# Second block's mixers: plain fp32 products over h replaced by three rounded products of split weights and activations, with x kept in DRAM meanwhile

## The chip, the cores and the metric

One Trainium2 chip; the program runs on one of its cores. The metric is the device time of one execution in microseconds (us). The kernel before takes 1880.48 us, the median of 3 runs (1879.76 to 1881.38).

## The reference

Two transformer-like blocks run one after the other on 512 tokens of width 1024. The first has an S5 and a sparse-attention mixer and an FFN; the change doesn't touch its arithmetic. The second block (`second_block`) is the one concerned: from the normed and modulated activations h (512 latent tokens) and hc (256 context tokens) it computes, with one weight matrix `w_in`, the inputs of two recurrent mixers of 4 heads each (mLSTM and HGRN):

```python
    q = _to_heads(jax.nn.silu(pf[..., :W]), H) * (HG_HEAD_DIM ** -0.5)
    v = _to_heads(pf[..., 3 * W:4 * W], H)
    g = p[..., 4 * W:5 * W]
    for j in range(2):
        z = pf[..., (1 + j) * W:(2 + j) * W]
        lf = jnp.logaddexp(jnp.log(lbj), jnp.log1p(-lbj) + jax.nn.log_sigmoid(z))
        k = (1 - lbj) * jax.nn.sigmoid(-z)
```

and, for the mLSTM, q and k after a 3x3 depthwise convolution and a silu, v, an output gate and four rows of gate logits. Both mixers run forwards and backwards, the outputs are normed per head and gated, multiplied by `w_out` and added to x; a second norm and a convolutional FFN follow.

## The kernel before

All five engines have programs of their own, written out in order and tied by semaphores; nothing is scheduled for them. Activations lie transposed, 128 channels on the partitions, DT = 8 tiles of T = 512 tokens (C = 256 for the context). A product over h is therefore 8 matmuls of 128x128 weights against 128x512 activations, summed in one PSUM bank.

The second block's mixers are the stretch from about 940 to 1490 us. In it:

- SyncE loads the weights in chunks of 128x1024 (512 KB, two DMAs) into the four quarters of `ring` (`half_ring`, `chunk`); chunk n takes the place of chunk n - 4. The order is `MIX_CHUNKS`: four chunks Va (HGRN values), zf0, zb0 (decays forwards and backwards of head 0), q0, four chunks Vb (mLSTM values), mlq0, mlk0, and then for each head i: zf, zb, q of head i+1, g of head i, mlq, mlk of head i+1, mo of head i. In the last round the products with `w_out` (A0 to A3) stand in place of the next head's.
- TensorE multiplies them in plain fp32: `project` (a 128-column weight slice, with hT of 512 or hcT of 256 columns) and `mixer_values` (128 tokens as weights against 512 columns of weights as the moving side). Between the projections stand the mixer's own products, in eleven units per head: `unit` n in the order `ORDER` (L1576, L1580, L1586), `hg_outputs`, `ml_scores`, `ml_outputs`, flips.
- Each unit needs two exponentials made by a chain: GpSimd subtracts sums (`differences`, L1042 to L1045), ScalarE exponentiates (`exps`), VectorE multiplies (`decayed`), TensorE computes (`unit`), VectorE puts it in its place (`assemble`). Three buffers go round, so the chain runs up to three units ahead.
- ScalarE also takes most projections out of PSUM: `value_copy`, `decay_gates`, `context_gates`, `silu`, `ml_copy`, and makes the mLSTM's weights (`ml_weights`, 12 exponentials). VectorE also does `decay_rates`, `decay_sums`, `ml_gaps`, `ml_convolve`, `ml_probs`, `ml_divide`, `tails`, `heads_out`, `out_add`.
- A table of PSUM banks (`mixer_tiles`) says which bank each result uses. Projections alternate between banks 3 and 4 ("dense"), so one waits until the result two before it has been read out.

Rounded (fp32r) products are already used in both FFNs and in the first block: a number is split in a rounded part (hi, by ScalarE) and the rest (lo, by VectorE or GpSimd), and hi*hi + lo*hi + hi*lo is summed.

## Time and profile before

| | us |
|---|---|
| median of 3 runs | 1880.48 |
| profiled execution | 1881.37 |
| its span | 1879.4 |
| TensorE busy | 1774.0 (94%) |
| VectorE busy | 1125.4 (60%) |
| ScalarE busy | 694.4 (37%) |
| GpSimd busy | 453.1 (24%) |
| granted TensorE clock, mean | 0.976 |

The span is what the profiler's records cover; 2.0 us of the execution lie around it. A busy share is an average over the whole span. On TensorE a record's duration includes the time in which a product drains, so in a stream of them the distance from one start to the next says what one costs, not its duration. A plain fp32 matmul leaves two records, a rounded one leaves one: x16 is one projection of 8 fp32 matmuls, x24 one of 8 triples.

### The profile page before, as it was taken

Reading aid. Unit: us, or ns where it says so; the run is one execution under the profiler, and the core shown is the slowest. Engines: PE = TensorE matmul, PEld = TensorE weight load, DVE = VectorE, ACT = ScalarE, POOL = GpSimd, SP = SyncE. Lnnn points to the kernel's source line nnn. Section 1 sums busy time; section 2 is a strip of 40 time slices with the busy share of each in tenths; the row PEclk is TensorE's granted clock in tenths of the full one; section 3 lists DMA queues with packets and bytes.
Section 4 is the critical chain, followed back from the end, with each engine's and each line's share of the span. In section 5 each row is a group of like instructions: output and inputs, shape, how many; then the busy total and the mean of one; then the engine's idle time right before and its main releaser. Section 6 shows DMA issues by size and latency. Waiting matters only on the chain.

```text
span 1879.4 us, 20624 instructions
## 1 busy us (share of the span) xinstructions
PE 1774.0 (94%) x7237; PEld 1252.8 (67%) x7237; DVE 1125.4 (60%) x2141; ACT 694.4 (37%) x1132; POOL 453.1 (24%) x444
## 2 busy tenths in 40 slices
PE   7998898999989999999999999989898899999996
PEld 3446654588867888888735455656555488888885
DVE  5967653344447755775633076656574587777776
ACT  3154556433443311332232162626260433333224
POOL 2732200030020100110001022222221066656552
PEclk9998799999999999999999999999999999999999
DMA  5254200143333553454203221202110323332311
GB/s 148 68 116 123 72 7 1 37 133 89 104 108 135 184 173 134 167 179 146 89 2 90 56 66 36 56 24 57 33 45 23 101 81 121 112 91 82 120 46 45
DMA packets 184812, 164.43 MB, mean 87 GB/s; under 512 B 17559, under 2 KB 168787, under 8 KB 184715
## 3 DMA queue, kind: packets, MB, share of 16 engines
q1 hardware_dynamic: 172363, 123.99, 21.7%
q0 software_dynamic: 11808, 39.29, 6.9%
q8 instruction: 46, 0.75, 0.2%
q14 instruction: 35, 0.29, 0.0%
q10 hardware_dynamic: 560, 0.12, 0.0%
HBM read 153.73 MB, written 4.21 MB: 84 GB/s over the span
## 4 chain that ended last, share of the span: by engine, by line
PE 77%; DVE 12%; issue 5%; ACT 3%; DMA 1%; POOL 1%; POOLq 0%; DVEq 0%; SPq 0%; ACTq 0%
PE bank L1425 27%; PE bank L1774 18%; PE bank L1535 10%; PE bank L1549 4%; DVE arena L2498 2%; PE bank L1662 2%; PE bank L1378 2%; PE bank L1364 2%; PE bank L1654 2%; PE bank L1218 2%; PE bank L1320 1%; DVE arena L3230 1%; PE bank L1613 1%; PE bank L1119 1%; DMA ring<-in_w_in 1%
## 5 line engine op out<-in xcount | busy, mean ns | idle before, releaser
L3368 DVE SCALAR_TENSOR_TENSOR arena<-bank,ffn_taps,arena 128x441 f32<-128x441 f32 (+2 forms) x352 | 220.4, 688 | 79.3 <-ACT arena L2458 79.3
L1535 PE MATMUL bank<-hT,ring 128*128 128x512 f32 x448 | 200.2, 602 | 6.4 <-DVE arena L3273 6.4
L2869 DVE TENSOR_TENSOR w_lo<-ring,w_hi 128x2048 fp32r<-128x2048 f32 x52 | 119.2, 2292 | 117.5 <-ACT w_hi L2059 113.7
L1425 PE MATMUL bank<-h_lo,w_hi 128*128 128x512 f32 x448 | 176.4, 394 | 3.2 <-DVE w_lo L2869 1.8
L2059 ACT CAST w_hi<-ring 128x2048 fp32r<-128x2048 f32 x52 | 99.1, 1906 | 176.9 <-PE bank L1425 176.4
L1425 PE MATMUL bank<-hT_hi,w_hi 128*128 128x512 f32 x384 | 153.5, 400 | 6.6 <-DVE h_lo L2955 5.9
L1535 PEld LDWEIGHTS bank<-hT,ring 128*128 128x128 f32 x448 | 85.1, 193 | 106.5 <-issue 99.2
L1076 POOL TENSOR_TENSOR w_lo<-ring,w_hi 128x2048 fp32r<-128x2048 f32 x21 | 99.6, 4744 | 170.4 <-ACT w_hi L2431 170.4
L1425 PE MATMUL bank<-act_hi,w_hi 128*128 128x512 f32 x352 | 137.9, 392 | 0.2
L1425 PE MATMUL bank<-act_lo,w_hi 128*128 128x512 f32 x352 | 131.8, 389 | 0.0
L1774 PE MATMUL bank<-hT_hi,w_hi 128*128 128x512 f32 x336 | 130.9, 390 | 1.0 <-POOL w_lo L1076 1.0
L1774 PE MATMUL bank<-hT_hi,w_lo 128*128 128x512 f32 x336 | 130.8, 389 | 0.0
L1774 PE MATMUL bank<-h_lo,w_hi 128*128 128x512 f32 x336 | 130.8, 389 | 0.0
L999 POOL DMA_DIRECT2D arena<-in_w_mod x48 | 36.0, 750 | 327.2 <-DVE rstd L2983 323.7
L2983 DVE SCALAR_TENSOR_TENSOR rstd<-arena,silu_c,rstd 128x256 f32<-128x256 f32 x224 | 101.4, 482 | 4.3
L1425 PE MATMUL bank<-hT_hi,w_lo 128*128 128x512 f32 x256 | 101.3, 396 | 0.0
L1425 PE MATMUL bank<-act_hi,w_lo 128*128 128x512 f32 x256 | 99.7, 390 | 0.0
L1425 PEld LDWEIGHTS bank<-h_lo,w_hi 128*128 128x128 f32 x448 | 85.3, 190 | 20.5 <-issue 3.5
L1425 PEld LDWEIGHTS bank<-hT_hi,w_hi 128*128 128x128 f32 x384 | 73.1, 190 | 24.4 <-issue 6.7
L1425 PEld LDWEIGHTS bank<-act_hi,w_hi 128*128 128x128 f32 x352 | 66.1, 188 | 13.8 <-issue 0.4
L1425 PEld LDWEIGHTS bank<-act_lo,w_hi 128*128 128x128 f32 x352 | 66.1, 188 | 13.5
L1774 PE MATMUL bank<-act_hi 128*128 128x512 f32 x176 | 69.3, 394 | 5.8 <-DVE xT L3353 5.0
(494 smaller groups left out, 3575.7 us busy)
## 6 DMA issues: line engine op xcount, KB each, us to landing
ring<-in_w_up SPq DMA_DIRECT2D x76, 512.0 KB, 4.5
arena<-in_w_mod POOLq DMA_DIRECT2D x48, 512.0 KB, 4.2
ring<-in_w_in SPq DMA_DIRECT2D x72, 256.0 KB, 3.1
ring<-in_w_down SPq DMA_DIRECT2D x32, 512.0 KB, 4.1
ring<-in_w_in SPq DMA_DIRECT2D x30, 512.0 KB, 4.0
arena<-in_w_down SPq DMA_DIRECT2D x22, 512.0 KB, 4.4
ring<-in_w_out SPq DMA_DIRECT2D x8, 512.0 KB, 3.8
ring<-in_w_out SPq DMA_DIRECT2D x16, 256.0 KB, 2.9
```

Of the source, the lines that this page charges most:

```text
L1076: pool.tensor_tensor(w_lo[:, j % 2, :], ring[:, j % 2, :], value(w_hi[:, j % 2, :]), ALU.subtract)\
L1218: ins = pe.matmul(acc[t % BANKS][:], w[:, k, m * P:(m + 1) * P], hT[:, k, :], start=k == 0, stop=k == DT - 1)
L1364: ins = pe.matmul(o[:, 0:T - b * P], kk[:, m, g, b * P:(b + 1) * P], q_ext[g][:, h % HPG, b * P:], start=True, stop=True)
L1378: ins = pe.matmul(o[:, b * P:], v_cols(m, b, h), probT[:, s % 4, 0:T - b * P], start=False, stop=h % 2 == 1 and j == PARTS - 1)
L1425: ins = pe.matmul(out, u[:, n % SLOTS, cols], v[:, k, :], start=start and k == w[0][0] and m == 0, stop=stop and k == w[-1][0] and m == 2)
L1535: ins = pe.matmul(o, w[:, k, :], src[:, k, 0:n], start=k == 0, stop=k == DT - 1)
L1549: ins = pe.matmul(o[:], src, w, start=k == 0, stop=k == DT - 1)
L1774: ins = pe.matmul(out, u[:, at:at + P], v[:, k, :], start=n == 0 and m == 0, stop=n == len(tiles) - 1 and m == 2)
L2059: sc.copy(w_hi[:, n % SLOTS, :], ring[:, n % SLOTS, :]).then_inc(hi_ready, 1)
L2869: ve.tensor_tensor(w_lo[:, n % SLOTS, :], ring[:, n % SLOTS, :], value(w_hi[:, n % SLOTS, :]), ALU.subtract)\
L2983: ins = ve.scalar_tensor_tensor(total, w, by, total, ALU.mult, ALU.add)
L3368: return ve.scalar_tensor_tensor(o[:, ys, xs], x[:, yt, xt], ffn_taps[:, at:at + 1], o[:, ys, xs], ALU.mult, ALU.add)
```

## The change

For every product over h or hc in the mixers (except the HGRN values of the context and the context's gate rows, which stay fp32):

- activations: ScalarE writes the rounded h into `hT_hi` (L2333 in the new program), VectorE the rest into `m_lo`; the same for the context (`hc_hi`, `hc_lo`). `m_lo` lies where x was. So x is stored to DRAM (`x_scr`, two DMAs of 1 MB) before, and VectorE waits for both; near the end of the third head round it is loaded back (2 MB) into places that are free by then (`x_back`), and `out_add` takes it from there.
- weights: 36 chunks are split. ScalarE copies each to its rounded part (`mix_high`, one cast of 128x1024), VectorE subtracts (`mix_low`, 128x1024) and puts the rest over the raw chunk. The first 15, up to zb1, have four places of their own for the high part (`early_hi`); later ones put it in the ring, which leaves two places, in turn, for a chunk: it is loaded when the one two before it is done.
- the gate weights `w_mgate` are split by GpSimd, padded to 128 columns.
- order: the context part of zf and zb now follows each of them directly, and mlc (the context part of mlk) stands inside mlk (`decay_last`, `ml_keys`); of zb and mlk the high products come first, then the context's, then the low ones. The gate rows of the context come ahead of those of the latents. Head 1's context decays move from head 0's round to before it.

```diff
-    for m in range(2):
+    for m in (1, 0):
         tile("dense", "gr", m)
...
+EARLY = CHUNK_AT["zb1"] + 1
+OUT_RAW = {"A0": 1, "A1": 2, "A2": 1, "A3": 2, "B0": 1, "B1": 0, "B2": 2, "B3": 3}
+
+
+def chunk_places():
+
+    raw, high, pairs = [], [], 0
+    for n, name in enumerate(MIX_CHUNKS):
+        if name in OUT_RAW:
+            raw.append(OUT_RAW[name])
+            high.append(None)
+        elif n < EARLY:
+            raw.append(n % WEIGHTS)
+            high.append(None)
+        else:
+            x = 0 if name in (f"g{MH - 1}", f"mo{MH - 1}") else pairs % 2
+            raw.append((0, 1)[x])
+            high.append((3, 2)[x])
+            pairs += 1
+    return raw, high
+
+
+CHUNK_RAW, CHUNK_HIGH = chunk_places()
...
+        hc_lo_c, = parts(hc_lo_c=(2, C))
...
+        m_lo, = parts(m_lo=(DT, T))
...
+        def high_of(name):
+
+            n = CHUNK_AT[name]
+            return early_hi[:, n % WEIGHTS] if n < EARLY else ring_r[:, CHUNK_HIGH[n]]
+
+        def low_of(name):
+
+            return ring_r[:, CHUNK_RAW[CHUNK_AT[name]]]
...
+                slot = CHUNK_RAW[n]
+                if name == "B1":
+                    finished(sp, "mo", MH - 1)
+                elif occupant(n) is not None:
+                    sp.wait_ge(chunk_used, started(MIX_CHUNKS[occupant(n) + 1]))
                 else:
                     sp.wait_ge(split_ready, SPLITS1 - SLOTS + slot // 2 + 1)
...
+            for h in range(2):
+                for c in range(4 * h, 4 * h + 4):
+                    copied(sp, T0["down1_1"] + c)
+                sp.dma_start(x_scr[:, 4 * h:4 * h + 4], xT[:, 4 * h:4 * h + 4]).then_inc(stored, 16)
...
+                    finished(sp, "mlk", MH - 1)
+                    sp.dma_start(area(HC_AT, 4, T), x_scr[:, 0:4]).then_inc(x_in, 16)
+                    sp.wait_ge(kq_ready, UNITS * (MH - 1))
+                    sp.dma_start(hg_k[:, 0].rearrange("p d n -> p (d n)"), x_scr[:, 4:7].rearrange("p k n -> p (k n)")).then_inc(x_in, 16)
+                    sp.dma_start(hg_q[:, 0, :], x_scr[:, 7]).then_inc(x_in, 16)
...
+            step.mark(pool.memset(value(w_mg_hi[:]), 0.0))
+            step(pool.memset(value(w_mg_lo[:]), 0.0))
+            step(pool.tensor_copy(w_mg_hi[:, :, 0:4 * MH], w_mgate[:]))
+            pool.tensor_tensor(w_mg_lo[:, :, 0:4 * MH], w_mgate[:], value(w_mg_hi[:, :, 0:4 * MH]), ALU.subtract)\
+                .then_inc(mgate_split, 1)
...
+            def splits(name, k):
+
+                w_ = [x(name).rearrange("p (k n) -> p k n", k=k) for x in (high_of, low_of)]
+                return w_, SPLITS1 + SPLIT_AT[name] + 1
+
+            def project(o, name, i, src, n=T, first=True):
+
+                (hi, lo), ready = splits(f"{name}{i}", DT)
+                pe.wait_ge(hi_ready, ready)
                 for k in range(DT):
-                    ins = pe.matmul(o, w[:, k, :], src[:, k, 0:n], start=k == 0, stop=k == DT - 1)
-                    if first and k == 0:
-                        ins.then_inc(chunk_used, 1)
+                    for v in range(2):
+                        ins = pe.matmul(o, hi[:, k, :], src[v][k][:, 0:n], start=k + v == 0, stop=False)
+                        if first and k + v == 0:
+                            ins.then_inc(chunk_used, 1)
+                pe.wait_ge(split_ready, ready)
+                for k in range(DT):
+                    ins = pe.matmul(o, lo[:, k, :], src[0][k][:, 0:n], start=False, stop=k == DT - 1)
                 return ins
 
...
+            def mixer_values(m, blocks_):
+
+                name = ("Va", "Vb")[m]
+                o = [begin("v", m, b) for b in blocks_]
+                last = blocks_[-1] == ST - 1
+                two = [splits(f"{name}{k}", 2) for k in range(4)]
+
+                def lows(k):
+
+                    (hi, lo), ready = two[k // 2]
+                    pe.wait_ge(split_ready, ready)
+                    for n, b in enumerate(blocks_):
+                        ins = pe.matmul(o[n][:], tokens(b, k, 0), lo[:, k % 2, :], start=False, stop=k == DT - 1)
+                        if k == DT - 1:
+                            end(ins)
+
...
             def decay_in(i, d):
 
                 name = ("zf", "zb")[d]
-                end(project(begin(name, i)[:], f"{name}{i}", hT, first=d == 0))
-
-            def decay_context(i):
-
-                o = begin("zc", i)
-                for d in range(2):
-                    ins = project(o[:, d * C:(d + 1) * C], f"{('zf', 'zb')[d]}{i}", hcT, C, first=d == 1)
+                end(project(begin(name, i)[:], name, i, lat))
+
+            def decay_context(i, d):
+
+                o = begin("zc", i) if d == 0 else mixed("zc", i)
+                return project(o[:, d * C:(d + 1) * C], ("zf", "zb")[d], i, con, C, first=False)
+
+            def decay_last(i):
+
+                o = begin("zb", i)
+                (hi, lo), ready = splits(f"zb{i}", DT)
+                pe.wait_ge(hi_ready, ready)
+                for k in range(DT):
+                    for v in range(2):
+                        ins = pe.matmul(o[:], hi[:, k, :], lat[v][k], start=k + v == 0, stop=False)
+                        if k + v == 0:
+                            ins.then_inc(chunk_used, 1)
+                end(decay_context(i, 1))
+                for k in range(DT):
+                    ins = pe.matmul(o[:], lo[:, k, :], lat[0][k], start=False, stop=k == DT - 1)
+                end(ins)
+
+            def ml_keys(i):
+
+                (hi, lo), ready = splits(f"mlk{i}", DT)
...
-            mixer_values(0, 0)
+            plain_values(0)
             pe.wait_ge(rstd_ready, 4)
-            mixer_values(0, 1)
+            plain_values(1)
+            o = begin("gr", 1)
+            for k in range(DT):
+                ins = pe.matmul(o[0:4 * MH, 0:C], w_mgate[:, k, :], xcT[:, k, :], start=k == 0, stop=k == DT - 1)
+            end(ins)
+            o = begin("gr", 0)
+            pe.wait_ge(mgate_split, 1)
             pe.wait_ge(h_ready, 4 * DT)
...
             for b in range(CT, ST):
-                mixer_values(0, b)
+                mixer_values(0, [b])
             decay_in(0, 0)
-            decay_in(0, 1)
-            decay_context(0)
-            end(project(begin("q", 0)[:], "q0", hT))
-            for b in range(ST):
-                mixer_values(1, b)
+            pe.wait_ge(h_ready, 5 * DT)
+            decay_context(0, 0)
+            decay_last(0)
+            end(project(begin("q", 0)[:], "q", 0, lat))
+            mixer_values(1, list(range(CT)))
+            for b in range(CT, ST):
+                mixer_values(1, [b])
 
...
+            def mix_high(name):
+
+                sc.copy(high_of(name), chunk_in(sc, name)).then_inc(hi_ready, 1)
 
             sc.wait_ge(mod_ready, 1)
-            shifted(hT, 0, 0, 0)
+            for c in range(DT):
+                sc.wait_ge(h_scaled, c + 1)
+                sc.activation(hT_hi[:, c, :], h_mix[:, c, :], ACT.Identity, bias=mod[:, c, 0:1]).then_inc(h_hi_ready, 1)
+            for k in range(4):
+                mix_high(f"Va{k}")
+            sc.wait_ge(h_ready, 3 * DT)
+            for c in range(DT):
+                sc.copy(hc_hi[:, c, :], xcT[:, c, :]).then_inc(h_hi_ready, 1)
...
-            for b in range(CT + 1, ST):
+            for b in range(CT + 1, ST - 1):
                 value_copy(0, b)
+            mix_high("zf0")
+            value_copy(0, ST - 1)
+            mix_high("zb0")
+            mix_high("q0")
             decay_gates(0)
             context_gates(0)
             silu(hg_q[:, 0, :], "q", 0)
+            for k in range(4):
+                mix_high(f"Vb{k}")
             decay_logs(0)
             for b in range(2):
                 value_copy(1, b)
             exps(0)
-            for b in range(2, 4):
-                value_copy(1, b)
+            value_copy(1, 2)
+            value_copy(1, 3)
             exps(1)
-            for b in range(4, ST):
-                value_copy(1, b)
+            value_copy(1, 4)
+            mix_high("mlq0")
+            value_copy(1, 5)
+            mix_high("mlk0")
...
                     if n == 3:
                         ml_weights(i)
+                        mix_high(f"g{i}")
...
                         for x in (qc, kc2):
                             sc.activation(x, x, ACT.Silu).then_inc(qk_ready, 1)
+                        if more:
+                            mix_high(f"mlq{i + 1}")
                         silu(hg_g[:, i, :], "g", i)
...
-            scaled(hT, xT, 0, rstd[:])
+            scaled(h_mix, xT, 0, rstd[:])
+            ve.wait_ge(stored, 32)
+            for c in range(DT):
+                ve.wait_ge(h_hi_ready, DT + c + 1)
+                ve.scalar_tensor_tensor(m_lo[:, c, :], h_mix[:, c, :], mod[:, c, 0:1], value(hT_hi[:, c, :]), ALU.add, ALU.subtract)\
+                  .then_inc(h_ready, 1)
+
+            def mix_low(name):
+
+                ve.wait_ge(hi_ready, SPLITS1 + SPLIT_AT[name] + 1)
+                ve.tensor_tensor(low_of(name), half_ring[CHUNK_RAW[CHUNK_AT[name]]], value(high_of(name)), ALU.subtract)\
+                  .then_inc(split_ready, 1)
+
+            finished(ve, "v", 0, 1)
+            for k in range(4):
+                mix_low(f"Va{k}")
+            for c in range(DT):
+                ve.wait_ge(h_hi_ready, 2 * DT + c + 1)
+                ve.tensor_tensor(hc_lo[c], xcT[:, c, :], value(hc_hi[:, c, :]), ALU.subtract).then_inc(h_ready, 1)
...
-                if name == "B":
+                if name == "A":
+                    ve.wait_ge(x_in, 16 * (TT + 3))
+                else:
                     read(ve, "A", t)
-                read_by(ve.scalar_tensor_tensor(xT[:, t, :], mixed(name, t)[:], mod[:, 2 * DT + t, 0:1], xT[:, t, :],
-                                                ALU.mult, ALU.add), name, t)
-
+                read_by(ve.scalar_tensor_tensor(x_back[t] if name == "A" else xT[:, t, :], mixed(name, t)[:],
+                                                mod[:, 2 * DT + t, 0:1], x_back[t], ALU.mult, ALU.add), name, t)
+
+            for name in ("zf0", "zb0", "q0"):
+                mix_low(name)
             decay_rates(0)
+            for k in range(4):
+                mix_low(f"Vb{k}")
             decay_sums(0)
             decayed(0)
+            for name in ("mlq0", "mlk0", "zf1", "zb1"):
+                mix_low(name)
...
+                    if n == 1 and i and more:
+                        mix_low(f"zb{i + 1}")
+                    if n in (2, 5, 6) and more:
+                        mix_low(f"{('q', 'mlq', 'mlk')[(2, 5, 6).index(n)]}{i + 1}")
+                    if n in (4, 8):
+                        mix_low(f"{('g', 'mo')[n // 8]}{i}")
...
+                    if n == 10 and i + 2 < MH:
+                        mix_low(f"zf{i + 2}")
...
```

What stands in a row, at three places. TensorE at the start of the stretch, behind the context's HGRN values (L1549, now L1643): the gate rows, before

```order
L1549 MATMUL bank<-ring,arena 128x512 [waits up_in1] x2
L1685 MATMUL bank<-hT,w_mgate 16x512 [waits acc_out3,h_ready]
L1685 MATMUL bank<-hT,w_mgate 16x512 x7
L1685 MATMUL bank<-arena,w_mgate 16x256 [waits bank_out4]
L1685 MATMUL bank<-arena,w_mgate 16x256 x7
L1549 MATMUL bank<-ring,hT 128x512 [waits chunk_loaded0,acc_out3]
```

and now

```order
L1643 MATMUL bank<-ring,arena 128x512 [waits up_in1] x2
L1834 MATMUL bank<-arena,w_mgate 16x256 [waits acc_out3]
L1834 MATMUL bank<-arena,w_mgate 16x256 x7
L1841 MATMUL bank<-hT_hi,w_mg_hi 128x512 [waits h_ready,mgate_split,bank_out4]
L1841 MATMUL bank<-m_lo,w_mg_hi 128x512
L1841 MATMUL bank<-hT_hi,w_mg_lo 128x512
```

The context's gate rows have come first and have bank 3 (`acc_out3`: the HGRN values of context block 0 must have been read out of it); those of the latents have become triples.

ScalarE in head round 1, at the end of `ml_weights` (L2336, now L2494), followed by the twelve exponentials of the CONTEXT unit (L2256, L2255), before

```order
L2336 ACTIVATE arena<-arena 128x384 [waits gap_ready]
L2336 ACTIVATE arena<-arena 128x128 [waits gap_ready]
L2336 ACTIVATE arena<-arena 128x512 [waits gap_ready]
L2256 ACTIVATE dist<-arena 128x128 [waits acc_full,sums_ready]
L2256 ACTIVATE dist<-arena 128x128
L2255 ACTIVATE dist<-arena 128x128
```

and now

```order
L2494 ACTIVATE arena<-arena 128x384 [waits gap_ready]
L2494 ACTIVATE arena<-arena 128x128 [waits gap_ready]
L2494 ACTIVATE arena<-arena 128x512 [waits gap_ready]
L2328 CAST ring_r<-ring 128x1024 [waits chunk_loaded0]
L2414 ACTIVATE dist<-arena 128x128 [waits acc_full,sums_ready]
L2414 ACTIVATE dist<-arena 128x128
```

The cast of the g chunk has come between them.

ScalarE a little later in the same round: the copies of the HALVES unit (L2299, now L2457), silu of q, silu of the convolved q and k (L2401, now L2574), silu of g and a table load, before

```order
L2299 COPY arena<-bank 128x512 [waits acc_full] x2
L2221 ACT_TABLE_LOAD
L2221 ACTIVATE arena<-bank 128x512 [waits acc_full]
L2401 ACTIVATE arena<-arena 128x512 [waits qk_conv]
L2401 ACTIVATE arena<-arena 128x768
L2221 ACTIVATE arena<-bank 128x512 [waits acc_full]
L2324 ACT_TABLE_LOAD
```

and now

```order
L2457 COPY arena<-bank 128x512 [waits acc_full] x2
L2379 ACT_TABLE_LOAD
L2379 ACTIVATE arena<-bank 128x512 [waits acc_full]
L2574 ACTIVATE arena<-arena 128x512 [waits qk_conv]
L2574 ACTIVATE arena<-arena 128x768
L2328 CAST ring_r<-ring 128x1024 [waits up_in0]
L2379 ACTIVATE arena<-bank 128x512 [waits acc_full]
L2482 ACT_TABLE_LOAD
```

The cast of the next head's mlq chunk stands ahead of the silu of g.

## Rows read from the trace of the kernel before

**Rows 1.** The page: busy time by engine, and the chain's shares.
```profile
PE 1774.0 (94%) x7237; PEld 1252.8 (67%) x7237; DVE 1125.4 (60%) x2141; ACT 694.4 (37%) x1132; POOL 453.1 (24%) x444
...
PE 77%; DVE 12%; issue 5%; ACT 3%; DMA 1%; POOL 1%; POOLq 0%; DVEq 0%; SPq 0%; ACTq 0%
```

**Rows 2.** One head round: PE, PEld, DVE, ACT, POOL busy (x); clock, DMA share, GB/s.
```profile
1205.84:1302.69 96.85, 92.07 (x390) 58.20 (x388) 58.66 (x141) 42.02 (x100) 24.15 (x38) 1.00 0.17 44
```

**Rows 3.** Groups by form: busy, mean ns of one, idle before and its releaser.
```profile
L1535 PE MATMUL bank<-hT,ring 128*128 128x512 f32 x448 | 200.2, 602 | 6.4 <-DVE arena L3273 6.4
...
L1269 PE MATMUL bank<-arena 128*128 128x64 f32 x64 | 7.3, 275 | 0.0
...
L2869 DVE TENSOR_TENSOR w_lo<-ring,w_hi 128x2048 fp32r<-128x2048 f32 x52 | 119.2, 2292 | 117.5 <-ACT w_hi L2059 113.7
...
L2059 ACT CAST w_hi<-ring 128x2048 fp32r<-128x2048 f32 x52 | 99.1, 1906 | 176.9 <-PE bank L1425 176.4
```

**Rows 4.** Timeline, PE, head round 1: start, duration, what [idle before <-releaser].
```profile
1206.73 7.03 PE L1535 MATMUL bank<-hT,ring 128*128 128x512 f32 x16
1213.60 1.06 PE L1576 MATMUL bank<-root,sq 128*128 128x128 f32 x8
...
1287.19 7.07 PE L1535 MATMUL bank<-arena,ring 128*128 128x256 f32 x32
1294.10 1.89 PE L1580 MATMUL bank<-root,sq 128*128 128x256 f32 x8
```

**Rows 5.** Timeline, PE: rounded products at the start of the second FFN.
```profile
1496.59 0.63 PE L1797 MATMUL bank<-hT_hi,w_lo 128*128 128x512 f32 x1
1497.02 0.63 PE L1797 MATMUL bank<-hT_hi,w_hi 128*128 128x512 f32 x1
...
1504.78 3.79 PE L1804 MATMUL bank<-h_lo,w_hi 128*128 128x512 f32 x16
```

**Rows 6.** Timeline, PE: its waits inside the head rounds.
```profile
1237.74 1.98 PE L1637 MATMUL bank<-arena 128*128 128x512 f32 x4 [1.59 <-DVE arena L3230]
...
1248.24 7.13 PE L1535 MATMUL bank<-hT,ring 128*128 128x512 f32 x16 [2.16 <-DVE arena L3273]
...
1345.08 8.83 PE L1535 MATMUL bank<-hT,ring 128*128 128x512 f32 x16 [2.16 <-DVE arena L3273]
...
1382.67 5.40 PE L1662 MATMUL bank<-arena,ring 128*128 128x512 f32 x8 [3.22 <-DVE xT L3284]
```

**Rows 7.** Timeline, the start of the mixers, VectorE, ScalarE and TensorE.
```profile
936.46 0.06 DVE L2937 MEMSET tick<- 128x1 f32 x1 [0.16 <-DVE xT L3019]
...
943.97 5.30 ACT L2176 ACTIVATE hT<-hT,mod 128x512 f32<-128x512 f32 x8 [0.88 <-DVE hT L3054]
...
955.23 7.04 PE L1685 MATMUL bank<-hT,w_mgate 128*16 128x512 f32 x16
...
992.26 2.67 DVE L3093 MEMSET arena<- 128x3128 f32 x1 [0.60 <-issue]
```

**Rows 8.** Timeline, ACT, in a head round.
```profile
1297.88 5.05 ACT L2336 ACTIVATE arena<-arena 128x512 f32<-128x512 f32 x12
1302.83 0.68 ACT L2256 ACTIVATE sq<-arena 128x128 f32<-128x128 f32 x2
...
1307.20 1.28 ACT L2221 ACT_TABLE_LOAD   x1
...
1308.99 1.35 ACT L2401 ACTIVATE arena<-arena 128x512 f32<-128x512 f32 x2
```

**Rows 9.** Timeline, DVE: the mLSTM's gaps in head round 0.
```profile
1096.96 4.13 DVE L3221 TENSOR_SCALAR arena<-arena 128x512 f32<-128x512 f32 x6
```

**Rows 10.** Timeline, POOL: two of the four subtractions for one unit.
```profile
1226.83 0.61 POOL L1042 TENSOR_TENSOR dist<-arena 128x256 f32<-128x256 f32 x1 [8.65 <-PE bank L1586]
1227.40 1.79 POOL L1043 TENSOR_TENSOR dist<-arena 128x256 f32<-128x256 f32 x1
```

**Rows 11.** The page: DMA issues, KB each, median us to landing.
```profile
ring<-in_w_in SPq DMA_DIRECT2D x72, 256.0 KB, 3.1
```

More of the change, by code:

```diff
@@ L148, in mixer_tiles @@
     tile("dense", "cols")
-    for name in ("mlq", "mlk", "mlc"):
+    for name in ("mlq", "mlc", "mlk"):
         tile("dense", name, 0)
-    tile("dense", "zf", 1)
-    tile("dense", "zb", 1)
+    decays(1)
     for i in range(MH):
@@ L169, in mixer_tiles @@
                 tile("dense", *("g", i))
+            if n == 6 and more:
+                tile("dense", "mlc", i + 1)
             if n in (5, 6):
@@ L174, in mixer_tiles @@
                     tile("ml", "s", i, 2 * (n - 5) + k)
-            if n == 7 and more:
-                tile("dense", "mlc", i + 1)
             if n == 7 and not more:
@@ L1738, in _ @@
                             ml_scores(i, s)
-                    if n == 7 and more:
-                        end(project(begin("mlc", i + 1)[:, 0:C], f"mlk{i + 1}", hcT, C, first=False))
                     if n == 7 and not more:
```

191 lines of the change are left out of this document (120 added, 71 removed).

## The prediction, made before the changed kernel had run

> **What bounds the kernel now.** I read the page first: TensorE is busy for 94% of the span, and 77% of the chain that ended last is its work [rows 1]. An average over the span says little about the mixers, so I then took one head round by itself: 96.85 us, TensorE busy 92.07, VectorE 58.66, ScalarE 42.02, GpSimd 24.15 [rows 2]. The reader is to see that TensorE sets the pace there, with some 4.8 us of waits, and that VectorE and ScalarE have room on average but not without end. Then the groups by form: the changed line L1535 alone has 448 records of 128x512 [rows 3], two to a product, so 224 products or 28 projections. Last the timelines, for what one projection costs from start to start, for where TensorE waits, and for what ScalarE does in a round one piece after another.
>
> **What one product costs.** A plain projection starts at 1206.73 and the unit behind it at 1213.60: 6.87 us, 0.859 us a product [rows 4]. A rounded product of 512 columns costs (3.79 - 0.39)/15 = 0.227 us (the 0.39 is one record's own duration; L1804, sixteen in a row [rows 5]), so a triple 0.680 and a projection 24 x 0.227 = 5.44 us. Gain: 1.43 us for each group of 8 products with 512 columns. By the FP8 and Floating Point Precision page of the Trainium skill, "TensorE Precision Notes", true FP32 takes four passes through the array; three passes would then be 0.644 us, and the 39 groups below would give 11 us more. The trace shows 0.680, and I go by it.
>
> Groups of 512 columns: 28 projections, 4 latent blocks of HGRN values, 6 blocks of mLSTM values, the latents' gate rows: 39 x 1.43 = 55.8 us.
>
> With 256 columns the trace has no rounded product. Plain ones: two groups in 1294.10 - 1287.19 = 6.91 us, 3.45 each [rows 4]. A rounded one can't be dearer than one of 512 columns, 0.227 us, and hardly cheaper than half of that, 0.113. A record of 64 columns costs 7.3/64 = 0.114 us though it has little to stream [rows 3], which I take as the pace of loading weights. It is the nearest row, so I take 0.115: a group of 24 costs 2.76 us, a gain of 0.69. There are 12 (two for each head's decays, one for its mlc): 8.3 us; at the upper bound 24 x 0.227 = 5.45, a loss of 2.0 each, 24 us in all.
>
> Sum of TensorE's work removed: **64.1 us**. If nothing became late, 1881.4 - 64 = 1817. The rest is what becomes late.
>
> **What is added elsewhere.** 36 casts on ScalarE: half of 1906 ns [rows 3], about 1.0 us each. 36 subtractions on VectorE: half of 2292 ns and some fixed part, 1.2 us. In a full round that is 7 of each: ScalarE 42 + 7 = 49, VectorE 58.7 + 8.4 = 67, out of some 88 us. They fit on average; what counts is where they stand in rows that are worked off in order.
>
> **Start of the mixers.** ScalarE ends the casts of h at 943.97 + 5.30 = 949.3 [rows 7]. Four casts of Va (4.0), eight casts of hc with 256 columns (0.3 each, between a 128-column one, 0.34 with its fixed part [rows 8], and half of 0.63; 2.4), a table load of 1.28 and two small ones (0.3) now stand ahead of the copy (0.6) that frees bank 3 for the context's gate rows: 957.9. TensorE is there at 955.2 [rows 7]: it waits 2.6 us. ScalarE then reads the two gate results in the old order, latents first, so the next values tile waits another 1.0. zf0's chunk lands and is cast 0.9 late: it is loaded while the last values tile runs, two DMAs at 3.1 us [rows 11], about 4 with the second, plus the cast. VectorE's mix_low of zf0 stands behind the gate rows' scans and the memset that ends at 992.26 + 2.67 = 994.9 [rows 7]; with the 0.5 by which those scans come later it ends at 996.6. TensorE wants it at 955.2 + 2.6 + 3.45 + 5.44 + 1.0 (values begin, 967.7) + 4 x 5.44 + 0.9 + 16 x 0.227 (zf0's high products) = 994.0: 2.5 to wait. The casts of Vb stand behind the silu of q0, which needs q0 finished: 0.6 + 1.0 = 1.6 us. Together **8.6 us**.
>
> The store of x: x is complete at 936.46 [rows 7]. I have no row for 1 MB; between one 256 KB DMA (3.1) and four of them one after another (12.4) it lands at 940 to 949. VectorE wants it at about 948.5, and m_lo, finished 5.4 us later, is wanted at 961. Cost nothing, at worst nothing still; it would cost from some 19 us on. The reload (2 MB) has a whole third of a round before the first out_add.
>
> **Head round 0.** The context decays that stood between unit 2 and the HALVES unit are gone from there. This unit's exponentials are multiplied by VectorE behind assemble(1) (0.6) and the first half of the gaps, 4.13 [rows 9], then 1.8 of its own: ready 6.3 us after unit 1, while TensorE has one unit, 0.9, to do. Wait **5.4**. Next g0: ScalarE's row from the decay gates to the cast of g is longer than TensorE's work up to g0, **3.7** by the same count as below, as it begins later here. Then mlq **2.1**. Together 11.2.
>
> **Head rounds 1 and 2.** Count from the end of zb (0). ScalarE: zb's two sigmoids 1.1, o_sig 0.5, context gates 1.2, table load 1.28, exps(5) 1.15, ml_weights 4.95 (1297.88 to 1302.83 [rows 8]), cast of g 1.0, hops 0.2: 11.4. TensorE: unit 2 0.9, HALVES 1.7, q 5.44, unit 4 0.9: 9.0. It waits 2.4. From there ScalarE: exps(6), two copies, up to the table load at 1307.20, 4.4; load 1.3; silu q 0.5; silus of q and k 1.3 [rows 8]; cast of mlq 1.0: 8.5. TensorE: g 5.44, unit 0.9: 6.3. It waits 2.2. So 4.6 us a round, 9.2 in the two. TensorE's old waits (1.59, 2.16 [rows 6]) hang on VectorE's answer to its own results and stay: moving mlc away takes nothing from them, as TensorE then has unit 8 sooner and VectorE answers sooner. A round gains 7 x 1.43 + 3 x 0.69 - 4.6 = 7.5 us. VectorE's heaviest place, the convolution before the next round, gets mix_low of zf (1.2) added, but TensorE's cover there grows by the context part of zf; it doesn't decide. Round 3 gains its two projections, 2.9; its A products stay plain.
>
> **The clock.** Rounded products start 0.43 apart at 1496.59 and 1497.02 instead of 0.227: the lower level, 1.2 GHz, behind a wait of 4.35 us of TensorE. The same cost a plain projection 8.83 against 7.13 behind the wait at 1345.08, and eight records 5.40 against some 3.4 behind that at 1382.67, but nothing behind the equal one at 1248.24 [rows 5, 6]. So a group of waits costs 0 or about 1.9 us. The change adds about six such groups; I take half, less what the next wait swallows: **5 us**, between 0 and 12.
>
> **Sum.** 64.1 - 8.6 - 11.2 - 9.2 - 5 = 30.1. From 1881.4 this is 1851.3 for a profiled execution (span 1849.3); the median of the runs lies 0.9 below the profiled execution: **1850.5 us**.
>
> **Rivals.**
> - *More is kept.* The ScalarE rows are shorter than I add up, or the new waits don't lower the clock. For it: ScalarE has 40% free even so. Against: the waits come out of the order, not the load. With half of the 29 us and no clock loss: 64.1 - 14.5 = 50, **1831**; range to 1820.
> - *GpSimd is held up.* One of its subtractions took 1.79 us where its like take 0.61, beside a product on VectorE with two operands from SBUF [rows 10]. mix_low is such an operation, and seven a round stand near subtractions that feed exps. If two a round hit the path at 1.2 us, with one unit made late by the same in the answer, 4 rounds x 2.4 = 10 us go: **1861**, to 1868. The SBUF — State Buffer page of the Trainium skill, "SBUF: two separate sides", has it as a rule: a VectorE instruction with two SBUF inputs and a GpSimd one that reads SBUF exclude each other for the whole instruction. The one row agrees; most of its neighbours had no delay.
> - *256 columns cost as much as 512.* 12 x (5.44 - 2.76) = 32 us: **1882**, no change. Against: a plain product halves exactly, 3.45 against 6.87.
> - *The clock stays low (slower).* Place: g, mlq and mo of the rounds, each behind a wait. At 0.43 a product a projection costs 10.3 instead of 5.44, 4.8 more. From 30/4.8, some 6 such projections, the gain is gone; with all eleven (g and mo four times, mlq three) it is 53 less the 5 counted: 1850.5 + 48 = **1898**. For it: three of four waits shown had some loss. Against: the loss shown there was 1.7 to 2 us, and then the clock was back.
>
> **How the numbers follow.** Chances: forecast 0.57 (its own range 1841 to 1860), more kept 0.15, GpSimd 0.16, 256 columns 0.05, clock 0.07. A difference under 0.2% (3.8 us) can't be told from none: same is 1876.7 to 1884.2. The 256-column case lies in it or just above: same 0.04, with the clock case slower 0.08, faster 0.88. The range 1832 to 1868 holds the forecast, the GpSimd case and half of the case that keeps more.
>
> **What would show it.** Right: rounded projections 5.4 us from start to start; 256-column groups at 2.8; TensorE waiting some 2 us for hi parts (ScalarE, L2328) ahead of g and mlq in rounds 0 to 2, 5 us ahead of round 0's HALVES unit for VectorE, 2 to 3 at the context's gate rows and at zf0's low part; a full round of about 89 us; x's store and reload waited for by nobody. Wrong: if the 256-column products start 0.2 us apart, if waits of several us stand elsewhere (mo, mlk, the A products behind the reload), or if the granted clock in the rounds falls clearly below 1.00.

## The result, and the profile after

The changed kernel takes **1872.08 us** (median of 5 runs, 1869.16 to 1874.66), the kernel before 1880.48 (1879.68 to 1881.38): a ratio of 0.9956, 95% interval 0.9942 to 0.9971. It is 8.4 us faster; 30 were forecast, and 1872.08 lies above the range's upper end of 1868. The direction was right, the size was not.

The page of the changed kernel, the lines that answer to [rows 1]:
```profile
PE 1733.9 (93%) x7645; PEld 1321.3 (71%) x7645; DVE 1176.7 (63%) x2193; ACT 730.2 (39%) x1176; POOL 461.1 (25%) x448
...
PE 71%; DVE 14%; ACT 8%; issue 4%; DMA 1%; POOL 1%; POOLq 0%; DVEq 0%; SPq 0%; ACTq 0%
```
TensorE is busy for 40 us less (1774.0 before), yet its span is only 7.5 us shorter (1879.4 to 1871.9), and 2.4 of those lie ahead of the mixers: x is complete at 934.1 instead of 936.46. That point lies anywhere between 933.5 and 936.9 in the kernels run here, though the experiments' edits all stand behind it. So in the profiled executions the mixers gained about 5 us. The shares of VectorE and ScalarE in the chain rose by 2 and 5 points: what was saved is now spent waiting.

From unit 0 of head round 1 to that of round 2, and on to that of round 3: PE, PEld, DVE, ACT, POOL busy (x); clock, DMA share, GB/s. Before:
```profile
1168.57:1265.41 96.84, 92.06 (x390) 58.20 (x389) 58.67 (x142) 42.02 (x99) 24.16 (x38) 1.00 0.17 44
1265.41:1363.95 98.54, 93.77 (x390) 58.80 (x389) 58.67 (x142) 42.01 (x99) 24.16 (x38) 0.98 0.15 43
```
and in the changed kernel:
```profile
1157.61:1257.83 100.22, 86.62 (x471) 72.53 (x470) 66.98 (x149) 48.49 (x106) 25.26 (x38) 0.93 0.16 43
1257.83:1356.07 98.24, 84.47 (x471) 70.82 (x470) 66.85 (x150) 47.54 (x105) 24.20 (x38) 0.95 0.23 70
```
Round 1, which took 96.84, now takes 100.22, and round 2 gained only 0.3. VectorE and ScalarE have the load that was forecast (67 and 48 to 49 us). In round 1 TensorE's idle time grew from 4.8 to 13.6 us, and its clock fell from 1.00 to 0.93.

What TensorE waited for in the mixers of the changed kernel, the largest rows that bear on the forecast (in total, times, longest):
```profile
PE bank L1620 <- DVE arena L3452: 12.8, 2, 6.4
PE bank L1620 <- ACT ring_r L2328: 7.1, 6, 2.5
PE bank L1620 <- DVE arena L3471: 7.1, 3, 2.8
PE bank L1789 <- DVE arena L3428: 7.0, 4, 2.2
PE bank L1732 <- DVE root L3383: 6.2, 1, 6.2
```
Rows three and four were there before (6.4 and 7.0). Row two holds the casts ahead of g and mlq, row five HALVES of round 0; both were forecast. Row one was not. It is the largest, and it stands at one place of each of rounds 1 and 2. TensorE and then VectorE there, in the changed kernel (start, duration, what):
```profile
1162.17 1.97 PE L1625 MATMUL bank<-hT_hi,ring_r 128*128 128x512 f32 x8
1170.52 0.58 PE L1620 MATMUL bank<-hc_hi,ring_r 128*128 128x256 f32 x1 [6.38 <-DVE arena L3452]
1170.90 0.42 PE L1620 MATMUL bank<-hc_lo_a,ring_r 128*128 128x256 f32 x1
1171.12 0.42 PE L1620 MATMUL bank<-hc_hi,ring_r 128*128 128x256 f32 x1
...
1156.83 10.58 DVE L3340 SCALAR_TENSOR_TENSOR arena<-arena,vec 128x441 f32<-128x441 f32 x18
...
1170.11 0.61 DVE L3452 SCALAR_TENSOR_TENSOR arena<-bank,arena 128x128 f32<-128x128 f32 x2
```
Moving `decay_context` of zf from behind unit 2 to right behind zf's latent part makes TensorE ask for a bank of the "ml" pair some 15 us sooner in the round (6.5 instead of 21.8 us from unit 0). The third mLSTM answer is still in it. VectorE divides that answer (L3452) only behind the 12 us convolution, which ends at 1167.4. The division comes at much the same distance from the answer as before; before, nobody wanted the bank so soon:
```profile
1166.62 10.57 DVE L3142 SCALAR_TENSOR_TENSOR arena<-arena,vec 128x441 f32<-128x441 f32 x18
...
1179.91 0.61 DVE L3254 SCALAR_TENSOR_TENSOR arena<-bank,arena 128x128 f32<-128x128 f32 x2
...
1190.34 7.07 PE L1535 MATMUL bank<-arena,ring 128*128 128x256 f32 x32
```
These are rows of the kernel before: convolution, division, and TensorE's first write into that bank, 9.8 us after the division.

The other number to read in these rows is the pace behind the wait: products of 256 columns 0.21 apart, where undisturbed ones in the same trace stand 0.12 apart:
```profile
1005.26 0.28 PE L1620 MATMUL bank<-hc_hi,early_hi 128*128 128x256 f32 x1
1005.38 0.28 PE L1620 MATMUL bank<-hc_lo_b,early_hi 128*128 128x256 f32 x1
```

**Where the 64.1 us went,** in the mixers (936.46 to 1496.03 before, 934.10 to 1488.83 after). TensorE's listed waits there add up to 28.0 us before and 65.2 after: 37.2 more. Products behind waits that run at the lower clock: the stretched groups, against the same groups undisturbed, come to about 16 us more than before, an estimate (zf0's low part 3.39 for 1.82; round 0's HALVES and q1 2.6; both context groups 4.4; g in rounds 1 and 2 3.2; the rest near mo, the first values of Vb and round 3). A rounded projection costs 5.57 instead of 5.44, and a context group 2.83 instead of 2.76: 39 x 0.13 + 12 x 0.07 = 5.9. Together 64.1 - 37.2 - 16 - 5.9 = 5.0, against 559.57 - 554.73 = 4.8 measured. The 16 is the softest of these terms.

### The profile page after: what moved, and what is told of

Read it like the earlier page. It is cut to its first block, busy times and chain, and to the rows that moved or that the text cites. A ratio compares the mean times of both kernels' runs of the same rounds, so it can differ in the third digit from the quotient of the medians.

```text
span 1871.9 us, 21559 instructions
## 1 busy us (share of the span) xinstructions
PE 1733.9 (93%) x7645; PEld 1321.3 (71%) x7645; DVE 1176.7 (63%) x2193; ACT 730.2 (39%) x1176; POOL 461.1 (25%) x448
## 4 chain that ended last, share of the span: by engine, by line
PE 71%; DVE 14%; ACT 8%; issue 4%; DMA 1%; POOL 1%; POOLq 0%; DVEq 0%; SPq 0%; ACTq 0%
PE bank L1509 27%; PE bank L1928 18%; PE bank L1620 3%; DVE arena L2678 2%; PE bank L1302 2%; PE bank L1814 2%; DVE arena L3340 2%; PE bank L1669 2%; PE bank L1462 2%; PE bank L1448 2%; PE bank L1625 1%; PE bank L1404 1%; PE bank L1806 1%; DVE arena L3428 1%; PE bank L1660 1%
## 5 line engine op out<-in xcount | busy, mean ns | idle before, releaser
L2638 ACT ACTIVATE arena<-bank,ffn_taps 128x512 f32<-128x512 f32 x44 | 30.1, 686 | 119.7 <-PE bank L1928 113.4
L1509 PE MATMUL bank<-h_lo,w_lo 128*128 128x512 f32 x192 | 74.7, 389 | 0.0
```

What stands on the lines that cost most here:

```text
L1509: ins = pe.matmul(out, u[:, n % SLOTS, cols], v[:, k, :], start=start and k == w[0][0] and m == 0, stop=stop and k == w[-1][0] and m == 2)
```

## The experiments

All times are medians; each was timed beside the kernel before, which gave 1880.4 to 1880.9. "After" is the changed kernel, 1872.1.

**1. The context part of zf later.**
```diff
 if n == 0 and i:
     if more:
         decay_in(i + 1, 0)
-        decay_context(i + 1, 0)
     else:
         out_first(0)
     hg_outputs(i - 1)
 if n == 1 and more and i:
+    decay_context(i + 1, 0)
     decay_last(i + 1)
...
```


> Edit to the changed kernel: TensorE does the context part of zf (8x3 products of 256 columns) behind the HGRN outputs and unit 1, just ahead of zb, instead of right behind zf's latent part. Nothing else moves. Theory A (a bank wait and its clock): in rounds 1 and 2 TensorE waited 6.38 us each for VectorE's L3452, which frees the bank that this part writes and stands behind the 12 us convolution; behind the wait 16+8 products took 5.3 instead of 2.8 us. Moved, it arrives at about 1170.4 in the old times, when the bank is free (1170.7): the wait falls below 0.5, the products run at 2.8, and 8.8 us a round go, 17 in all: 1855. Theory B (VectorE is the limit at this place, whatever TensorE does first): unit 1 or the outputs take over the wait, and the time stays within 4 us of 1872.

Measured 1854.3 us (ratio to the kernel before 0.9842 to 0.9875), 17.8 less than after: theory A to the microsecond. Its TensorE at that place:
```profile
1166.61 5.52 PE L1765 MATMUL bank<-arena 128*128 128x128 f32 x48
1171.96 1.06 PE L1728 MATMUL bank<-root,sq 128*128 128x128 f32 x8
1173.13 0.39 PE L1620 MATMUL bank<-hc_hi,ring_r 128*128 128x256 f32 x1
1173.36 0.28 PE L1620 MATMUL bank<-hc_lo_a,ring_r 128*128 128x256 f32 x1
```
The outputs and unit 1 come first, neither waits, and the context part follows with no wait. This one misplaced call cost 18 of the missing 22 us. In the profiled executions the mixers are 17.0 us shorter than after's (537.7 for 554.7), which is the 12.8 of waiting and the 4.4 by which the two context groups had been slow.

**2. The same bank freed sooner.** The other end of the same wait.
```diff
-if n == 0 and i:
-    ml_divide(i - 1, 1)
...
 if n == 10 and more:
+    ml_divide(i, 1)
     ml_convolve(i + 1)
```


> Edit to the changed kernel: VectorE divides the second pair of mLSTM answers ahead of the next round's convolution, not behind it. TensorE's order stays. Theory A: the bank is free some 3 us after the last answer (at 1160.3 instead of 1170.7), so the 6.38 us wait and the slow products behind it go; the convolution ends 5 us later and unit 1's factors with it (1173.9 where TensorE is at 1172.3), a wait of 1.6 and some clock: 6.5 us a round are left, 13 in all: 1859. Theory B (VectorE is the limit here): what is gained at the bank is lost at unit 1 and 2 and at silu of q and k: within 4 us of 1872.

1861.7 us, 10.4 less than after. The bank wait is gone; the later convolution (it starts at 1162.41 here) hands a part back:
```profile
PE bank L1728 <- DVE root L3383: 5.9, 2, 5.4
```
That is 0.50 at round 1's unit 1 (round 2 has 0.52 in a row of its own), and 5.39 at unit 1 of round 3, where TensorE has 8.8 instead of 13.7 us of work between units 0 and 1. Theory A's mechanism, with a price at a place it had not named. Both ends of the wait have now been moved, and each removes it, so it is this bank and this division.

**3. More work in the wait.** TensorE does zf's latent part twice.
```diff
-decay_in(i + 1, 0)
+o = begin("zf", i + 1)
+project(o[:], "zf", i + 1, lat, first=False)
+end(project(o[:], "zf", i + 1, lat))
 decay_context(i + 1, 0)
```


> Edit to the changed kernel: in rounds 1 and 2 TensorE computes zf's latent part twice into the same bank (24 more products of 512 columns a round, 5.44 us of work; the second pass overwrites the first, the result is the same). Theory A (the clock falls because TensorE stood still): the added work fills 5.4 of the 6.38 us wait, the wait is 1 us, the products behind it run at full clock, 2.8 instead of 5.3 us: 2.4 us a round less in spite of more work, 1867. Theory B (the lower clock behind the wait has nothing to do with the standing still): the added work hides in the wait and nothing else changes, 1872. Theory C (the wait isn't at a fixed time but follows the work): 5.4 a round more, 1883.

1865.2 us (1862.0 to 1871.0): 10.9 us more work for TensorE, and 6.9 us less time than after. TensorE of this kernel at the place:
```profile
1169.82 0.39 PE L1620 MATMUL bank<-hc_hi,ring_r 128*128 128x256 f32 x1 [0.92 <-DVE arena L3454]
1170.04 0.28 PE L1620 MATMUL bank<-hc_lo_a,ring_r 128*128 128x256 f32 x1
1170.16 0.28 PE L1620 MATMUL bank<-hc_hi,ring_r 128*128 128x256 f32 x1
...
1171.80 1.10 PE L1625 MATMUL bank<-hc_hi,ring_r 128*128 128x256 f32 x8
```
Behind the waits of 0.92 and 0.96 that are left in rounds 1 and 2, the products run at full pace. So the slow ones come from TensorE having stood still, and 4 to 5 us of after's time are that alone. The gain is 2 us more than theory A asked; the four executions lie 9 us apart, and no row says where these 2 come from.

**4. The casts earlier in ScalarE's row.** g's cast stands behind 4 of ml_weights' 12 exponentials, mlq's ahead of the HALVES copies.
```diff
 for n in range(2 * ST):
+    if n == 4:
+        mix_high(f"g{i}")
...
     ml_weights(i)
-    mix_high(f"g{i}")
 if n == 4:
+    if more:
+        mix_high(f"mlq{i + 1}")
     weights(i, HALVES, a_half[:, 0:2], a_half[:, 2:4])
...
         sc.activation(x, x, ACT.Silu).then_inc(qk_ready, 1)
-    if more:
-        mix_high(f"mlq{i + 1}")
     silu(hg_g[:, i, :], "g", i)
```


> Edit to the changed kernel: on ScalarE the cast of g stands behind the first 4 of the 12 exponentials of the mLSTM weights instead of behind all 12, and the cast of mlq ahead of the two copies of the HALVES unit instead of behind the silus. Theory A (the casts' place in ScalarE's row makes TensorE wait ahead of g and mlq, and the clock falls behind it): waits of 2.28 and 2.49 ahead of g in rounds 1 and 2, 1.80 ahead of mlq in round 0, and 1.6 us of clock behind each go: some 8 to 11 us, 1862. Theory B (the transfer is what comes last: g's piece is asked for only when q's first product has started, and lands 3 to 4 us later): more than 1 us of each wait stays, 1868 to 1872.

1869.9 us, 2.2 less than after (the intervals of the ratios overlap, 0.9933 to 0.9966 and 0.9942 to 0.9971). The time is in theory B's range, and the difference can't be told from none, but neither theory holds as written. The wait ahead of g is gone, so the piece of g is there in time (against B), but others stand in its stead:
```profile
PE bank L1620 <- ACT arena L2379: 3.7, 3, 1.2
...
PE bank L1728 <- ACT arena L2457: 3.1, 2, 1.6
```
They are for ScalarE's copies of HALVES and its silu of q, which frees the bank of mlq. ScalarE's row between zb and mlq is too long as a whole. Experiment 7 takes work out of it.

**5. The start of the mixers.** ScalarE's `value_copy(0, 0)` and `(0, 1)` ahead of the eight casts of hc; VectorE's memset of `sums` behind the low parts of zf0, zb0, q0.
```diff
-sc.wait_ge(h_ready, 3 * DT)
-for c in range(DT):
-    sc.copy(hc_hi[:, c, :], xcT[:, c, :]).then_inc(h_hi_ready, 1)
...
 for b in range(CT):
     value_copy(0, b)
+sc.wait_ge(h_ready, 3 * DT)
+for c in range(DT):
+    sc.copy(hc_hi[:, c, :], xcT[:, c, :]).then_inc(h_hi_ready, 1)
...
-step.mark(ve.memset(sums[:], 0.0))
...
     mix_low(name)
+step.mark(ve.memset(sums[:], 0.0))
 decay_rates(0)
```


> Edit to the changed kernel, start of the mixers alone: ScalarE copies the two plain value tiles out of their banks ahead of its eight casts of hc (instead of behind them and a table load), and VectorE's 2.67 us memset of the sums stands behind the low parts of zf0, zb0 and q0 instead of ahead of them. Theory A (order on ScalarE and VectorE): the waits of 2.25 us ahead of the context's gate rows and of 1.75 ahead of zf0's low part go, and the 1.6 us that zf0's eight low products took too much behind it: 4 to 5.5 us, 1867. Theory B (these waits only hand the time on, to the next values tile, to zb0 or to Vb): within 2 us of 1872.

1864.8 us, 7.3 less: theory A, with somewhat more than it asked. Neither the wait for the gate rows' bank (2.25 before the edit) nor the one for zf0's low part (1.75) is left among TensorE's.

**6. Round 1's zb into round 0** (on top of experiment 1).
```diff
 decay_in(1, 0)
-decay_context(1, 0)
-decay_last(1)
...
-if n == 1 and more and i:
+if n == 1 and more:
     decay_context(i + 1, 0)
     decay_last(i + 1)
...
```
zb1's high part moves from early_hi to ring_r for this, and the slots of later pieces are mirrored.

> Edit to the first experiment's kernel (context part of zf later; 1854.3 us): TensorE also does round 1's context decays and zb (8.2 + 2.8 us) behind unit 1 of head round 0 instead of ahead of round 0, with zb1's high part in the ring. Theory A: HALVES of round 0 waited 6.22 us because the chain unit 0, GpSimd's differences, ScalarE's exponentials, VectorE's product takes some 7 to 9 us, and only two units (1.8 us) stood in between; with 8.2 us and more of work there it is ready. The wait and some 2.6 us of slow products behind it go: 8 us, 1846. Theory B (ScalarE's reading of zf and zb, now later, holds up what follows): the wait moves to q1 or g0 and less than 3 us are gained, 1852 to 1856.

1858.1 us, 3.8 slower than experiment 1. Neither theory had this. TensorE, then VectorE:
```profile
1082.10 2.04 PE L1728 MATMUL bank<-root,sq 128*128 128x128 f32 x8 [6.43 <-DVE root L3381]
...
1070.10 10.59 DVE L3338 SCALAR_TENSOR_TENSOR arena<-arena,vec 128x441 f32<-128x441 f32 x18
1080.59 0.77 DVE L2676 TENSOR_TENSOR sq<-sq,arena 128x256 f32<-128x256 f32 x2
```
The wait at HALVES is gone, as theory A had it, but one as long has come at unit 1. Its factors (L2676) stand behind the first convolution on VectorE. So far 11 us of TensorE's work stood between that convolution's start and unit 1; this work now comes behind unit 1.

**7. Casts of g and mlq on VectorE** (on top of experiment 1).
```diff
     ml_weights(i)
-    mix_high(f"g{i}")
...
-    if more:
-        mix_high(f"mlq{i + 1}")
     silu(hg_g[:, i, :], "g", i)
...
+def mix_high(name):
+
+    ve.tensor_copy(high_of(name), chunk_in(ve, name)).then_inc(hi_ready, 1)
...
 if n == 3 and more:
     decay_rates(i + 1)
+if n == 3:
+    mix_high(f"g{i}")
+if n == 4 and more:
+    mix_high(f"mlq{i + 1}")
```
The removed lines are ScalarE's, the new ones VectorE's.

> Edit to the first experiment's kernel (1854.3 us): the casts of g and mlq are done by VectorE, each just ahead of the factors of the next unit, instead of by ScalarE. In the run with the casts earlier in ScalarE's row the wait ahead of g went and 1.5 us of wait came ahead of the next unit and 1.2 ahead of mlq, both on ScalarE's other work. Theory A (it is the length of ScalarE's row between zb and mlq that is too long by some 2.5 us a round, not the place of the casts): with 2 us taken off it, the waits of 2.3 to 2.4 ahead of g and 0.2 to 1.8 ahead of mlq fall below 0.5 in all, and the clock's share behind them: 8 us, 1846. Theory B (VectorE's row gets too long instead, or g's piece lands too late): 1852 or more.

1848.6 us, 5.8 less than experiment 1. The waits ahead of g are gone, 1.0 and 1.2 are left ahead of mlq for ScalarE's silu of q. Two casts less on ScalarE do what their re-ordering did not: theory A, two thirds of its size.

**8. All four orders together** (1, 5, 6, 7).

> The edits of the first experiment and of the three above together (context part of zf later, zb1 in round 0, start order, casts of g and mlq on VectorE). If the waits are independent, the gains add: 1854.3 - 5 - 8 - 8 = 1833, with the share of the clock uncertain by some 5 us. If one hides behind another: 1840 or more.

1843.6 us (0.9790 to 0.9817), not the 1833 of gains that add. Yet they do add, as each was measured: 1872.1 - 17.8 - 7.3 - 5.8 + 3.8 = 1845.0. What failed is the forecast for edit 6, which brings its own wait of 6.4 along here too.

**9. Unit 1's factors ahead of the first convolution** (on top of 6).
```diff
+decayed(1)
 ml_convolve(0)
...
-    if UNITS * i + n + 1 < STEPS:
+    if 1 < UNITS * i + n + 1 < STEPS:
         decayed(UNITS * i + n + 1)
```


> Edit to the kernel of r6 (zb1 in round 0; 1858.1 us, 4 slower than without): VectorE makes the factors of unit 1 of round 0 ahead of the first convolution, not behind it. In r6 the wait of 6.22 us ahead of HALVES had only turned into one of 6.43 ahead of unit 1, released by VectorE. Theory A (the 11.7 us convolution on VectorE is in the way once more): unit 1 no longer waits, HALVES doesn't either, and 6.4 us plus the slow products behind go: 1858 - 8 = 1850, 4 below the first experiment's 1854.3. Theory B (the chain unit 0, GpSimd, ScalarE, VectorE for HALVES is too long in any case, by a convolution that now ends later): the wait comes back ahead of unit 2 or HALVES, 1855 or more.

1847.0 us, 11.0 less than 6 and 7.3 less than experiment 1. No unit of round 0 waits for VectorE any more, and the convolution was in the way for the second time. But g0's wait grows from 2.0 to 3.9, and there it is in the way for the third, by way of GpSimd (then VectorE and ScalarE):
```profile
1077.94 6.83 POOL L1126 TENSOR_TENSOR sq<-arena 128x256 f32<-128x256 f32 x1 [22.40 <-PE bank L1728]
...
1084.21 0.68 DVE L3391 COPY arena<-bank 128x512 f32<-128x512 f32 x1
...
1086.95 0.63 ACT L2418 ACTIVATE sq<-sq 128x512 f32<-128x512 f32 x1 [7.26 <-POOL root L1129]
```
GpSimd's first subtraction for HALVES now meets the running convolution and takes 6.83 us where its like take 0.6. It ends 0.56 after VectorE has come to a copy that takes its input from a bank. ScalarE's exponentials wait for it, and ScalarE reads zb 2.5 us after it is complete, instead of 0.2 in experiment 6. That is about the 1.9 by which g0's wait has grown.

**10. The same on top of 8.**

> The same edit to the kernel with all orders (1843.6 us). If theory A holds: 1836. If B: 1841 or more.

**1834.4 us** (1830.8 to 1841.5; ratio 0.9734 to 0.9776), theory A's 1836, 46 us under the kernel before and 37.6 under the changed one, with the same arithmetic. It is the best version of this study. GpSimd's subtraction takes 6.82 here too; what that costs was not tried. Of TensorE's new waits these are the largest left:
```profile
PE bank L1620 <- ACT arena L2374: 3.4, 3, 1.2
...
PE bank L1669 <- ACT early_hi L2335: 2.1, 2, 1.7
PE bank L1669 <- ACT sq L2500: 1.1, 1, 1.1
```

## Why the prediction was wrong

**The step that failed** is the sentence on rounds 1 and 2 that VectorE's heaviest place, the convolution, "doesn't decide", as TensorE's cover there grows by the context part of zf. The context part was counted as cover, and it is the piece that waits. I followed each moved group to its operands and not to the bank it writes: who holds it, and behind what on that engine's row its reading stands. The forecast had all it needed for that: in the rows of VectorE before, shown above, the division stands behind the convolution. By steps, forecast and measured:

| step | forecast | measured |
| --- | --- | --- |
| rounded product, 512 columns | 0.227 us, projection 5.44 | 0.227, projection 5.57 |
| group of 256 columns | 2.76 us | 2.83 |
| start of the mixers, waits | 8.6 us | 10.4 |
| round 0 | 5.4 + 3.7 + 2.1 = 11.2 | 6.2 + 0.2 + 1.8 = 8.2 |
| waits ahead of g and mlq, rounds 1, 2 | 9.2 us | 2.5 + 2.6 = 5.1 (with g's slow products 8.3) |
| bank of zf's context part | 0 | 12.8 |
| clock | 5 (0 to 12) | about 16 |
| x's store and reload | 0 | 0 |

The places that the forecast had named cost nearly what it gave them, with gains and losses among them that cancel: 8.6 + 11.2 + 9.2 + 5 = 34.0 forecast, and 10.4 + 8.2 + 5.1 + (16 - 4.4) = 35.3 measured. The rest is the bank with the slow products behind it, 12.8 + 4.4 = 17.2, the dearer groups, 5.9, and 0.7 more of an old wait.

The first two steps and x's transfers held. The 2.76 came out of a row of 64 columns, taken as the pace of loading weights; that loading sets the pace was not tested, and half of 0.227 would have given nearly the same, so here the number is confirmed and the reason is not. The small difference in the projections is a first product of 0.31 to 0.42 us in most groups (0.42 here), and 0.47 us for each pair in groups that read early_hi:
```profile
1192.88 0.58 PE L1620 MATMUL bank<-hT_hi,ring_r 128*128 128x512 f32 x1
1193.30 0.40 PE L1620 MATMUL bank<-m_lo,ring_r 128*128 128x512 f32 x1
1193.53 0.39 PE L1620 MATMUL bank<-hT_hi,ring_r 128*128 128x512 f32 x1
...
1196.71 1.98 PE L1625 MATMUL bank<-hT_hi,ring_r 128*128 128x512 f32 x8
```
Round 0's HALVES wait came where it was put, at 6.2 for 5.4 (0.6 + 4.13 + 1.8 is 6.5 and not 6.3, and the last term took 2.3). The waits ahead of g and mlq came at the places named, 2.3 for 2.4 and 0.2 for 2.2 in round 1. The small second one is not a shorter row on ScalarE: from the end of g's cast to the end of mlq's it takes 8.4 us for 8.5. It is small because g itself ran slow. In experiment 2 g ran at full pace behind the same wait, and the wait ahead of mlq is 1.77. First experiment 2, then after:
```profile
1195.10 0.47 PE L1620 MATMUL bank<-hT_hi,ring_r 128*128 128x512 f32 x1 [2.28 <-ACT ring_r L2328]
...
1203.49 0.47 PE L1620 MATMUL bank<-hT_hi,ring_r 128*128 128x512 f32 x1 [1.77 <-ACT ring_r L2328]
...
1210.24 0.47 PE L1620 MATMUL bank<-hT_hi,ring_r 128*128 128x512 f32 x1 [0.19 <-ACT ring_r L2328]
```
From the start of g to that of mlq it is 8.39 here and 8.38 in after (1201.86 to 1210.24): ScalarE sets it, and the clock costs nothing at this place. Rounds 1 and 2 were to take 89 and, from 98.54, 91 us. They took 100.2 and 98.2, and 90.0 and 91.7 in experiment 1, where the bank is out of the way:
```profile
1160.22:1250.18 89.96, 82.64 (x471) 69.21 (x470) 67.49 (x149) 48.59 (x106) 25.18 (x38) 0.98 0.18 48
1250.18:1341.86 91.68, 82.59 (x470) 69.17 (x469) 67.47 (x150) 47.55 (x105) 24.36 (x38) 0.98 0.26 75
```
So the rest of the rounds' account was within 1 us.

**The clock** was sized too small: about 16 us for 37 us of new waits, where I had 5 for 29. Some of it only took the place of a wait, as at g and mlq. Its kind was right. TensorE was slower in pieces, and back at full pace 3 to 6 us later, here g of round 1 in the changed kernel, behind a wait of 2.28:
```profile
1203.42 0.63 PE L1620 MATMUL bank<-hT_hi,ring_r 128*128 128x512 f32 x1
1203.85 0.63 PE L1620 MATMUL bank<-m_lo,ring_r 128*128 128x512 f32 x1
...
1206.71 0.40 PE L1620 MATMUL bank<-hT_hi,ring_r 128*128 128x512 f32 x1
```
0.43 apart is the 1.2 GHz level, 0.23 the 2.4 GHz level. The rival in which the clock stays low did not come about.

**The other rivals.** In the changed kernel GpSimd was held up, but not on the path. Six of its subtractions took 1.60 to 1.65 us in the head rounds, against two of 1.79 before; each of the six lies beside a mix_low, here in the changed kernel:
```profile
1210.20 1.63 POOL L1126 TENSOR_TENSOR sq<-arena 128x256 f32<-128x256 f32 x1 [7.91 <-PE bank L1728]
...
1210.13 1.23 DVE L3254 TENSOR_TENSOR ring_r<-ring,ring_r 128x1024 fp32r<-128x1024 f32 x1 [3.08 <-ACT ring_r L2328]
```
No unit in rounds 1 to 3 waited for it. In experiment 9 it came on the path, with 6.83 us beside the convolution; there it was kept out by a whole row of VectorE instructions. That is what the Trainium skill's SBUF — State Buffer page states under "SBUF: two separate sides": a VectorE instruction with two SBUF inputs and a GpSimd one that reads SBUF keep each other out for the whole instruction. The trace agrees: 0.61 alone, 1.60 to 1.65 beside one of 1.23. It holds VectorE up too: two mix_low that began inside a subtraction took 1.63 and 1.42 where most take 1.22. That 256 columns cost as much as 512 is refuted by the 0.12 us above.

## What to carry to other kernels

When a change moves an instruction forward, follow its output as well as its inputs: the buffer it writes, who reads that last, and what long piece stands ahead of that reading on its engine. Here one 12 us convolution on VectorE stood ahead of such a reading, and moving one call was worth 18 us. Three later edits (2, 6 and 9) met the same convolution again, the last one through GpSimd. A wait can cost more than its own length: here about 16 us of slower products came with 37 us of new waits, and work that nobody needs paid where it filled one. But where the next wait is set by another engine, the slower products only shorten that wait.

## What the runs showed that was not expected

- Twenty-four added products a round made the kernel 6.9 us faster (experiment 3).
- Whether a given wait costs the clock anything differs from one profiled execution to the next. The high part of g in round 1 stood behind a wait of 2.28 or 2.29 in seven of the kernels. It took 5.3 us in three of them (after, 1, 5) and 3.75 in four (2, 3, 6, 9). Each kernel has one trace, so it is not shown whether the kernel or the execution decides. The 1.6 us didn't lengthen the round: in all seven, mlq starts 8.38 or 8.39 us after g.
- A cast of 128x1024 takes 1.03 us on ScalarE, and on VectorE mostly 0.68. The six of experiments 7, 8 and 10 that took 0.84 to 1.04 all began inside a GpSimd subtraction (experiment 7; start, duration):
```profile
1187.42 0.68 DVE L3256 CAST ring_r<-ring 128x1024 fp32r<-128x1024 f32 x1
...
1192.15 0.66 POOL L1129 TENSOR_TENSOR root<-arena 128x256 f32<-128x256 f32 x1
1192.33 1.04 DVE L3256 CAST ring_r<-ring 128x1024 fp32r<-128x1024 f32 x1 [1.16 <-DMA ring<-in_w_in]
```
- A rounded product of 512 columns costs 0.227 us and one pass of a plain one 0.859/4 = 0.215. The Trainium skill's page "TensorE: Matmul & The Clock Gate", under "Wait — 56ns, not 53.3ns?", gives about 0.216 us for 512 columns at the full clock; plain products agree with it, rounded ones take 5% more. At the low clock it gives 0.427, which the 0.43 above bears out.
